# Stick-breaking heads: softplus terms added up over the key tiles on VectorE, two triangles per block on TensorE, one product for a head's meta rows

## What was changed

The three wider tiles get the sum of the later tiles added on VectorE: tile 2 takes tile 3, tile 1 takes tile 2, tile 0 takes tile 1, each on the columns they share, in this order. What TensorE multiplies then holds running totals over the tiles. A tile's scores take the own triangle on its own totals, and the complementary triangle, which replaces the matrix of ones, on the next tile's totals. The meta rows take tile 0's totals in one product of 512 columns for each part. ScalarE's rounding of both pieces waits for the last addition.

```diff
-        tri, ones_, ident_r = (consts_r[:, 128 * i:128 * i + 128] for i in range(3))
+        tri, comp, ident_r = (consts_r[:, 128 * i:128 * i + 128] for i in range(3))
...
+        sp_made, sp_added = sem("sp_made"), sem("sp_added")
...
                 for n in range(2):
                     v = piece_of(sp_[:, h % 2, :], n)
                     dve.wait_ge(ln_done, 2 * h + n + 1)
-                    dve.scalar_tensor_tensor(v, piece_of(scores(h), n), 0.0, v, ALU.max, ALU.add).then_inc(sp_done, 1)
+                    dve.scalar_tensor_tensor(v, piece_of(scores(h), n), 0.0, v, ALU.max, ALU.add).then_inc(sp_made, 1)
+                dve.wait_ge(sp_made, 2 * h + 2)
+                v = sp_[:, h % 2, :]
+                for n, j in enumerate((2, 1, 0)):
+                    own, next_, w = Z_AT[j] + P, Z_AT[j + 1], Z_WIDTH[j + 1]
+                    m = dve.tensor_tensor(v[:, own:own + w], v[:, own:own + w], v[:, next_:next_ + w], ALU.add)
+                    m.then_inc(sp_done if j == 0 else sp_added, 2 if j == 0 else 1)
+                    if j:
+                        dve.wait_ge(sp_added, 2 * h + n + 1)
+                dve.wait_ge(sp_done, 2 * h + 2)
...
                     for to in range(NT):
-                        for j in range(NT - 1, to - 1, -1):
-                            m = pe.matmul(z_cols(h, to, j), lhsT=tri if to == j else ones_, rhs=terms(j), start=False,
-                                          stop=part == 1 and j == to, skip_group_check=True)
+                        if to < NT - 1:
+                            pe.matmul(z_cols(h, to, to + 1), lhsT=comp, rhs=terms(to + 1), start=False, stop=False,
+                                      skip_group_check=True)
+                        m = pe.matmul(z_cols(h, to, to), lhsT=tri, rhs=terms(to), start=False, stop=part == 1,
+                                      skip_group_check=True)
                 m.then_inc(z_summed, 1)
                 for part in range(2):
                     terms = lambda j: spr[:, part, Z_AT[j]:Z_AT[j] + Z_WIDTH[j]]
-                    for j in range(NT):
-                        pe.matmul(ps[:, SUM_BANK, P * j:], lhsT=meta_keys(ones_meta, h), rhs=terms(j),
-                                  start=h == 0 and part == 0 and j == 0, stop=False, skip_group_check=True)
+                    pe.matmul(ps[:, SUM_BANK, :], lhsT=meta_keys(ones_meta, h), rhs=terms(0),
+                              start=h == 0 and part == 0, stop=False, skip_group_check=True)
...
-    tiles = [np.where(r >= c, -1.0, 0.0), np.full((P, P), -1.0), np.eye(P), masked(c > r), own,
+    tiles = [np.where(r >= c, -1.0, 0.0), np.where(r < c, -1.0, 0.0), np.eye(P), masked(c > r), own,
```

## What the kernel has to compute

```python
def stick_breaking_attention(q, k, v, valid):
    B, L, H, d = q.shape
    scale = d ** -0.5
    ...
    for blk in range(L // BLOCK):
        ...
        z = jnp.einsum('bqhd,bkhd->bhqk', q[:, q0:end], k[:, :end],
                       preferred_element_type=jnp.float32) * scale
        mask = (s[None, :] < t[:, None]) & valid[None, :end]
        log_beta = jax.nn.log_sigmoid(z)
        log_1m = jnp.where(mask, log_beta - z, 0.0)
        rev = lax.cumsum(log_1m, axis=3, reverse=True)
        suffix = jnp.concatenate([rev[..., 1:], jnp.zeros_like(rev[..., :1])], axis=-1)
        w = jnp.where(mask, jnp.exp(log_beta + suffix), 0.0)
        outs.append(jnp.einsum('bhqk,bkhd->bqhd', w.astype(v.dtype), v[:, :end]))
    return jnp.concatenate(outs, axis=1)
```

## Baseline

| | |
|---|---|
| Time, median of 3 runs | 1096.72 us (1093.95 to 1098.36) |
| Profiled execution: its own time, and span | 1098.07 us, 1096.3 us |
| TensorE products busy (PE) | 1027.7 us, 94% |
| VectorE busy (DVE) | 654.2 us, 60% |
| ScalarE busy (ACT) | 465.4 us, 42% |
| GpSimd busy (POOL) | 253.2 us, 23% |
| Mean granted TensorE clock | 0.989 of full |

### One profiled run, no edit

How to read it: one execution, slowest core, us unless ns; L and a number is a source line. 1 busy time by engine, 2 the same in 40 slices (tenths; PEclk the granted TensorE clock), 3 DMA queues, 4 the chain that set the end, 5 groups by cost and what they waited for, 6 DMA issues and landing times.

```text
span 1096.3 us, 16535 instructions
## 1 busy us (share of the span) xinstructions
PE 1027.7 (94%) x6367; PEld 912.5 (83%) x6367; DVE 654.2 (60%) x1037; ACT 465.4 (42%) x819; POOL 253.2 (23%) x169
## 2 busy tenths in 40 slices
PE   5999989899999989999999999999989889999996
PEld 5998777799998777799988889998867767888896
DVE  4677778927577778937435575488457874123203
ACT  4445444424434544515348576323455552212221
POOL 1216000002125100002233031133422432233242
PEclk9999999999999999999999999999989999999999
DMA  7433001222423201132332021023210011322311
GB/s 250 121 96 115 21 20 39 78 90 66 129 81 91 80 20 39 39 116 74 97 115 77 1 71 34 13 85 109 77 58 1 1 39 59 115 96 81 122 47 77
DMA packets 79776, 80.61 MB, mean 74 GB/s; under 512 B 5440, under 2 KB 77248, under 8 KB 79696
## 3 DMA queue, kind: packets, MB, share of 16 engines
q1 hardware_dynamic: 78080, 77.17, 22.5%
q10 hardware_dynamic: 1616, 2.36, 0.6%
HBM read 77.42 MB, written 2.10 MB: 73 GB/s over the span
## 4 chain that ended last, share of the span: by engine, by line
PE 66%; issue 17%; DVE 10%; ACT 5%; POOL 1%; DMA 1%; DVEq 0%; SPq 0%; POOLq 0%; ACTq 0%
PE ps L1596 18%; PE ps L1598 17%; PE ps L1597 17%; PE ps L1632 2%; PE ps L1630 2%; PE ps L1631 2%; ACT pw L946 2%; DVE pwt L1308 2%; PE ps L1875 1%; DVE small L1533 1%; PE ps L1733 1%; DVE wlo L1015 1%; DMA raw<-in_w_in 1%; PE ps L1686 1%; PE ps L1685 1%
## 5 line engine op out<-in xcount | busy, mean ns | idle before, releaser
L513 POOL TENSOR_TENSOR wlo<-raw,whi 128x2048 fp32r<-128x2048 f32 (+1 forms) x31 | 136.4, 4400 | 311.6 <-ACT whi L769 311.6
L1596 PE MATMUL ps<-whi,hhi 128*128 128x256 f32 x544 | 156.8, 288 | 7.0 <-DVE hlo L1006 4.4
L1598 PE MATMUL ps<-whi,hlo 128*128 128x256 f32 x544 | 155.3, 286 | 0.0
L1597 PE MATMUL ps<-wlo,hhi 128*128 128x256 f32 x544 | 155.3, 285 | 0.0
L1596 PE MATMUL ps<-hhi,whi 128*128 128x512 f32 x288 | 113.8, 395 | 2.2 <-ACT tg L961 1.3
L1597 PE MATMUL ps<-hlo,whi 128*128 128x512 f32 x288 | 112.9, 392 | 0.0
L1596 PEld LDWEIGHTS ps<-whi,hhi 128*128 128x128 f32 x544 | 105.7, 194 | 8.3 <-DVE hlo L1006 3.1
L1598 PE MATMUL ps<-hhi,wlo 128*128 128x512 f32 x288 | 112.7, 391 | 0.0
L769 ACT ACTIVATE whi<-raw 128x2048 fp32r<-128x2048 f32 (+1 forms) x35 | 63.5, 1815 | 101.7 <-PE ps L1598 101.7
L1597 PEld LDWEIGHTS ps<-wlo,hhi 128*128 128x128 f32 x544 | 105.9, 195 | 0.1
L1598 PEld LDWEIGHTS ps<-whi,hlo 128*128 128x128 f32 x544 | 105.7, 194 | 0.0
(11 more groups left out here) (294 smaller groups left out, 2578.4 us busy)
## 6 DMA issues: line engine op xcount, KB each, us to landing
raw<-in_w_in SPq DMA_DIRECT2D x45, 1024.0 KB, 5.3
raw<-in_w_out SPq DMA_DIRECT2D x12, 1024.0 KB, 5.1
raw<-in_w_branch_swa SPq DMA_DIRECT2D x4, 1024.0 KB, 5.1
raw<-in_w_in SPq DMA_DIRECT2D x4, 512.0 KB, 3.8
raw<-in_w_branch_sb SPq DMA_DIRECT2D x4, 512.0 KB, 3.4
out<-x SPq DMA_DIRECT2D x4, 512.0 KB, 2.6
x<-in_x ACTq DMA_DIRECT2D x3, 512.0 KB, 7.0
ws<-in_spatial_w SPq DMA_DIRECT2D x2, 512.0 KB, 7.2
```

The costliest lines, as they stand in the source:

```text
L513: pool.tensor_tensor(wlo[s][:, 0:n, :], raw[s][:, 0:n, :], whi[s][:, 0:n, :].bitcast(F32), ALU.subtract).then_inc(slab_split, 1)
L1596: pe.matmul(out_ap, lhsT=lhi(k), rhs=rhi(k), start=first and k == 0, stop=False, skip_group_check=True)
L1597: pe.matmul(out_ap, lhsT=lhi(k), rhs=rlo(k), start=False, stop=False, skip_group_check=True)
L1598: m = pe.matmul(out_ap, lhsT=llo(k), rhs=rhi(k), start=False, stop=last and k == n - 1, skip_group_check=True)
```

## On the chip

Change in run time: +0.69%.

The changed kernel takes 1103.69 us (median of 4 runs, 1102.79 to 1105.27) against 1096.43 us for the kernel before in the same comparison. The ratio is 1.0069, 95% interval [1.0044, 1.0094]: slower by 0.7%.

What follows compares the result with a forecast made beforehand. TensorE busiest, with a VectorE and ScalarE loop nearly as long: late heads save 0.7 us each, two early heads lose up to 1.8 each, first and last save in full; gain 1 to 4 us, 1094.3 us, range 1089 to 1100.

Steps and rivals of the forecast that it cites:

- the other side: Seven gaps between heads: most of the 1.8 us stays exposed, about 0.9 us lost in each, about 1103 us.
- TensorE's saving: Sums and meta rows on TensorE: fewer columns take 1.3 us off each head, some 11 us over eight if unbound.
- the early heads: Two heads whose next scores wait for the previous head's output read on VectorE: up to 1.8 us more each.
- The longer chain: Softplus start to end of low parts: from 3.2 to about 5.0 us, 1.8 us more, additions about 1.1 us.
- The slack of 1.3 us ahead of the sums: Before TensorE's sums: the low parts were ready only 1.3 us before the sums began.
- The late heads: Loop from scores to sums, late heads: closes in about 13.0 us against 13.7, saving 0.7 us each, not 1.3.
- The first head: First head, like the last: saves its TensorE time in full.

Runs made afterwards that it cites:

- TensorE's side alone: Changed kernel without the three VectorE additions, each softplus piece released by itself as before; 1092.17 us, ratio 0.9961 to the kernel before.

## Looking back

### Why the prediction was wrong

The main cause of the measured 7 us: the change puts 1.42 us of additions on VectorE into each head's chain, and VectorE has no room for them where its cast of the previous head's weights is held up by GpSimd (up to 4.24 us instead of 0.83). So the additions come through almost in full, while the shorter TensorE work gives back only 4 us. The three additions alone, put into a kernel that already had the shorter TensorE work and ScalarE's rounding held back behind both softplus pieces, cost 10.6 us (1093.1 to 1103.69 us). With GpSimd's splitting of weight slabs (it takes the low parts of blocks of projection weights) cut out of the heads' stage (586 to 700 us) the changed kernel took 1097.51 us and the kernel before 1096.69 us, so all but 0.8 us of the loss hangs on additions and held casts coming together, with the low clock that followed their waits. How much of the 10.6 us the additions would still cost without GpSimd isn't measured: the kernel without additions was not run that way.

The prediction was a gain of 1 to 4 us, at 1094.3 us with a range of 1089 to 1100. It named 1103 us as the other side, for the case that most of the longer chain stayed exposed in every head. The time came out at that figure, but not on that path: instead of about 0.9 us in each of seven gaps between heads, one gap became 0.31 us shorter and one 3.11 us longer. A gap is here the time from the start of one head's suffix sums to that of the next.

- TensorE's saving, 1.3 us a head by the column rate: right in size. From the start of the sums to the scores behind them it was 4.07 us (619.86 to 623.93) and is 2.62 us (621.38 to 624.00) at full clock, 1.45 less. With this side alone the kernel took 1092.17 us, 4 us less and not 11. The late gaps were 1.5 us shorter each, but two scores then waited 2.24 and 1.68 us for the output read (0.81 and 0.24 before), as the prediction's step on the early heads implied, and the granted clock around these waits was 0.72.
- The longer chain, 1.8 us more on 3.2: right in kind, too small. It measured 5.44 us, 2.25 more. The additions took 1.42 us instead of 1.1. The other 0.85 us is the rounding that no longer runs under the second softplus piece, which the prediction counted; tried alone, beside TensorE's side, it cost 0.9 us in all (1093.1 against 1092.17 us).
- The slack of 1.3 us ahead of the sums: a little too large, and taken for every head. In the late heads the low parts were ready 1.1 us before the sums began (646.43 and 647.54); in head 1 they came last already, with TensorE waiting 0.27 us.
- The late heads, each to save 0.7 us: this is the step that failed. It took each gap as a loop of scores, Abs, Exp, Ln, softplus and low parts, with the softplus ready when ScalarE's Ln is. On VectorE the softplus stands behind the cast and the low part of the previous head's weights. Where GpSimd runs beside it the cast takes 3.7 to 4.2 us and not 0.83, and VectorE is then late for the softplus: gaps 4 to 5 and 6 to 7 came out 0.75 and 1.1 us longer than before (14.36 against 13.61, 14.95 against 13.86). Gap 5 to 6, whose cast took 0.83 us, grew by 1.3 us (13.61 to 14.93) at a granted clock of 0.75 from 664 to 670 us, and was 13.39 us when TensorE's waits were filled with products that add zeros: there it was the clock. In the changed kernel without GpSimd's slab work the last two gaps are 13.37 and 13.38 us against 13.61 and 13.86 before: there the step holds, with 0.2 to 0.5 us saved.
- The first head, to save its TensorE time in full: the same failure. Gap 0 to 1 grew by 2.3 us (13.99 to 16.25), with a cast of 4.24 us in it. Without GpSimd's work it was 13.80 us.
- The early heads, to lose up to 1.8 us each: the right wait, and the right sum only by luck. The two gaps with the output read in them grew by 0.55 us (head 1 to 2, 17.66 to 18.21) and by 3.11 us (head 3 to 4, 14.04 to 17.15). Without GpSimd's work the second still grew by 2.05 us (to 16.09), so this part doesn't hang on the casts.
- TensorE's clock was left out. The new waits of 2 us and more are followed by stretches at the lower level of 1.2 GHz: behind the first of them the granted clock is 0.50 of full from 604 to 608 us, head 1's two meta-row products take 1.16 us where those of head 2 take 0.68, and the mean granted clock of the heads' stage is 0.93 against 1.00. With these waits filled by products that add zeros the clock stayed at 1.00 and the kernel took 1101.5 us, 2 us less, at the edge of what the intervals can tell. So by this run the clock is some 2 of the 7 us: several of the slow stretches fall where TensorE would wait anyway.

On the casts the Trainium skill, "SBUF — State Buffer", section "SBUF: two separate sides", says that VectorE and GpSimd share one pair of ports under an exclusive lock: a VectorE instruction in a two-port mode, which it says a float32 copy from SBUF to SBUF enters, blocks while a GpSimd instruction that started first is running. By that rule a cast that meets a slab split of 4.6 us can't be done before its end. The trace agrees: all four long casts end 0.68 us behind GpSimd's row, though they start 1.1 to 1.6 us behind its start.

On the clock, the Trainium skill, "TensorE: Matmul & The Clock Gate", section "HAM oscillation — how this bites in real kernels", tells of a kernel whose products start at the lower clock again after each wait for a DMA. The waits here are for VectorE. The trace agrees for those of 3.22, 2.07, 2.02 and 2.34 us, and shows no fall behind those of about 1 us; two waits of 2.08 us in other runs were not followed by a fall either.

### What to carry to other kernels

Work taken off the busiest engine and put on an idle one is free only if it lies off the chain that feeds the busy one. Compare the slack at that wait (here 1.1 us in most heads and none in one) with the whole lengthening (2.25 us), and do it gap by gap, with VectorE's queue order and with each duration as it is beside GpSimd, not the best one of the group. A spread in a group (0.83 to 4.24 us for one cast) is a sign of a collision; a cheap run that cuts the other party out of the way tells what it costs. Make it before and after a change: here the same collisions cost 0 us and 6 us.

### What was unexpected of the hardware

- A VectorE cast of 128x1280 from SBUF to SBUF took 0.83 us alone and up to 4.24 us beside GpSimd's subtraction of 4.6 us, ending 0.68 us behind it each time. ScalarE's instructions on 1,280 columns in the same stretches kept their 1.21 to 1.28 us.
- The same long casts cost the kernel before nothing clear of noise (1096.69 without them, 1097.18 in that comparison with them, ratio 0.9999 [0.9987, 1.0010]) and the changed one 6 us (1097.51 against 1103.69).
- The length of a TensorE wait alone didn't decide the clock. Waits of 2.08 us ahead of head 2's scores, in the run with filled waits and in the changed kernel without GpSimd's slab work, left the granted clock at 1.00. One of 2.07 us ahead of head 4's scores in the changed kernel lies in a stretch of 6 us with 0.80, and with TensorE's side alone one of 1.68 us at the same place lies in one with 0.72. What parts them isn't settled by these runs.
